# Twenty-four products of the identity between the last scatter and the last down products of a mixture-of-experts kernel

## The edit

In the last step's down products TensorE now waits first for the activations (`t_evac`), and then issues six products of the identity in front of the wait for each of the four experts' down pieces, 24 in all. They are issued whether or not the piece is there already.

```diff
             def last_down():
 
                 n, items = NSTEPS - 1, ITEMS_OF[NSTEPS - 1]
+                pe.wait_ge(t_evac, n + 1)
                 for item in range(items):
+                    keep_busy(6)
                     part_loaded(pe, EXPERT_NO[n, item], 2)
-                pe.wait_ge(t_evac, n + 1)
                 tiles = [dn_tile(EXPERT_NO[n, item]) for item in range(items)]
```

## What the kernel has to compute

```python
def _moe(h, w_router, router_bias, w_expert_gate_up, w_expert_down, w_shared_gate_up, w_shared_down):
    ...
    combine = jnp.sum(jax.nn.one_hot(ei, N_EXPERTS, dtype=jnp.float32) * w[..., None], axis=1)
    gu = jnp.einsum('td,edf->etf', t, w_expert_gate_up)
    g, u = jnp.split(gu, 2, axis=-1)
    act = jax.nn.silu(g) * u * combine.T[:, :, None]
    routed = jnp.einsum('etf,efd->td', act, w_expert_down)
    sg, su = jnp.split(t @ w_shared_gate_up, 2, axis=-1)
    shared = (jax.nn.silu(sg) * su) @ w_shared_down
    return (routed + shared).astype(jnp.float32).reshape(bsz, length, d)

    # the rest of the layer, and the final norm
    xf = xf + gate2 * _moe(...)
    y = _rmsnorm(xf, final_norm_g)
```

## Where the time went without the edit

| | before |
|---|---|
| time, median of 3 runs (lowest to highest) | 809.54 us (809.45 to 810.4) |
| time of the profiled execution, its span | 810.74 us, 808.9 us |
| TensorE busy | 771.5 us, 95% of the span |
| VectorE busy | 374.3 us, 46% |
| ScalarE busy | 239.8 us, 30% |
| granted TensorE clock, mean of the span | 0.987 |
| DMA, mean over the span | 352 GB/s |

### Profiler output for the unedited kernel

One profiled execution on the slowest core, in us unless ns is written; L12 is line 12 of the kernel. 1 busy time (PEld: TensorE's weight loads), 2 busy tenths in 40 slices (PEclk: granted clock), 3 DMA queues, 4 the chain that ended last, 5 costly groups with the idle time before them and its releaser, 6 DMA issues.

```text
span 808.9 us, 13210 instructions
## 1 busy us (share of the span) xinstructions
PE 771.5 (95%) x5450; PEld 526.4 (65%) x5450; DVE 374.3 (46%) x765; ACT 239.8 (30%) x427; POOL 22.4 (3%) x22
## 2 busy tenths in 40 slices
PE   5999999999999999999999899799999999989994
PEld 3689897899999999955455344364564764544542
DVE  1267999889998666463222211122222111221214
ACT  3254747354354444131111111111111101211111
POOL 1000010100100100200000000000000000000000
PEclk9999999999999999999999999899999999999998
DMA  9999798633634299799999999999999999999995
GB/s 354 408 399 343 282 396 306 207 105 105 201 113 155 107 333 409 307 410 424 365 425 426 427 431 428 428 428 435 427 428 425 432 428 430 427 429 430 425 422 217
DMA packets 63342, 284.73 MB, mean 352 GB/s; under 512 B 4880, under 2 KB 7216, under 8 KB 43568
## 3 DMA queue, kind: packets, MB, share of 16 engines
q1 hardware_dynamic: 62848, 282.67, 86.6%
q10 hardware_dynamic: 432, 1.18, 0.4%
HBM read 280.67 MB, written 3.16 MB: 351 GB/s over the span
## 4 chain that ended last, share of the span: by engine, by line
PE 75%; DMA 14%; DVE 5%; SPq 3%; issue 1%; ACT 1%; POOL 0%; DVEq 0%; POOLq 0%; ACTq 0%
PE bank L2291 18%; DMA slot_pair<-in_w_expert_gate_up 10%; PE bank L2351 8%; PE bank L1837 6%; PE bank L1839 5%; PE bank L1842 5%; PE bank L2197 4%; PE bank L2169 4%; DMA slot_dn<-in_w_expert_down 3%; PE bank L1786 3%; SPq L663 3%; PE bank L1859 2%; PE bank L1861 2%; PE bank L1863 2%; PE bank L1934 2%; PE bank L1823 2%
## 5 line engine op out<-in xcount | busy, mean ns | idle before, releaser
L2291 PE MATMUL bank<-slot_pair,xg 128*32 128x512 f32 (+2 forms) x1040 | 190.0, 613 | 10.2 <-DMA slot_pair<-in_w_expert_gate_up 10.2
L2291 PEld LDWEIGHTS bank<-slot_pair,xg 128*32 128x32 f32 (+2 forms) x1040 | 61.9, 129 | 131.0 <-issue 116.0
L2351 PE MATMUL bank<-slot_dn,act_t 128*64 128x512 f32 (+2 forms) x488 | 91.2, 596 | 4.7 <-ACT act_t L1059 4.7
L1625 DVE SCALAR_TENSOR_TENSOR act_r<-bank,w_slot,sil 128x256 f32<-128x256 f32 x26 | 12.6, 484 | 172.6 <-ACT sil L1057 172.6
L1639 DVE TENSOR_TENSOR y_lo<-bank,y_hi 128x512 fp32r<-128x512 f32 x52 | 36.0, 692 | 68.6 <-ACT y_hi L1072 68.6
L1057 ACT ACTIVATE sil<-bank 128x256 f32<-128x256 f32 x26 | 10.0, 385 | 187.6 <-PE bank L2291 187.6
L1173 DVE TENSOR_TENSOR ring_lo<-ring,ring_hi 128x1024 fp32r<-128x1024 f32 x44 | 52.9, 1219 | 15.6 <-ACT ring_hi L838 15.5
L2351 PEld LDWEIGHTS bank<-slot_dn,act_t 128*64 128x64 f32 (+2 forms) x488 | 29.4, 127 | 47.2 <-issue 46.4
L1072 ACT ACTIVATE y_hi<-bank 128x512 fp32r<-128x512 f32 x52 | 31.1, 597 | 91.9 <-PE bank L2351 84.6
L1234 DVE SCALAR_TENSOR_TENSOR conv<-upad,dw,conv 128x256 f32<-128x256 f32 x120 | 52.8, 513 | 0.0
L838 ACT ACTIVATE ring_hi<-ring 128x1024 fp32r<-128x1024 f32 x44 | 44.7, 1059 | 24.5 <-PE bank L1863 19.0
(11 more groups left out here) (324 smaller groups left out, 1174.5 us busy)
## 6 DMA issues: line engine op xcount, KB each, us to landing
slot_pair<-in_w_expert_gate_up SPq DMA_DIRECT2D x39, 2048.0 KB, 27.2
slot_dn<-in_w_expert_down SPq DMA_DIRECT2D x62, 1024.0 KB, 26.6
slot_pair<-in_w_expert_gate_up SPq DMA_DIRECT2D x50, 1024.0 KB, 12.2
ring<-in_w_in SPq DMA_DIRECT2D x15, 2048.0 KB, 11.2
ring<-in_w_ada SPq DMA_DIRECT2D x12, 2048.0 KB, 10.6
ring<-in_w_proj_hgrn SPq DMA_DIRECT2D x2, 2048.0 KB, 8.0
ring<-in_w_out SPq DMA_DIRECT2D x2, 2048.0 KB, 10.8
ring<-in_w_proj_conv SPq DMA_DIRECT2D x1, 2048.0 KB, 8.7
```

The lines of the kernel that those rows point to most:

```text
L2291: ins = mm(bank[2 + b][row:row + width, :], xg[:, k, c:c + width], w[:, k % 4, :], start=(k == 0), stop=(k == KD - 1))
L2351: ins = mm(out[row:row + width, :], act_t[:, c, row:row + width], weights[item][:, c, h * 512:(h + 1) * 512], start=(c == 0), stop=(c == 1))
```

## Expected

TensorE, working in order, was taken to hold up all that follows the last down products: 3.48 us later start less 1.65 us faster clock gives 1.83 us; 809.54 + 1.83 = 811.4 us, range 810.5 to 812.3.

## Timing with the edit

About level: a run takes 0.27% more time than it did.

| | before | after |
|---|---|---|
| time, median of 10 executions each, taken side by side (lowest to highest) | 810.11 us (809.22 to 811.13) | 812.47 us (811.14 to 813.54) |
| ratio after to before, 95% interval | | 1.0027 (1.0017 to 1.0037) |
| time of the profiled execution, its span | 810.74 us, 808.9 us | 811.23 us, 809.4 us |
| TensorE matmul instructions (a product of the identity is two) | 5450 | 5498 |
| granted TensorE clock, mean of the span | 0.987 | 0.991 |

The kernel is slower by 2.4 us by the medians, by 2.2 us (1.4 to 3.0) by the ratio. The two profiled executions are only 0.5 us apart, because the one of after came to its last step earlier: its first spare product of the gate and up wait starts at 776.80, that of before at 777.88. So the last step has to be compared from a common mark, and not by the spans.

A forecast was written before the change was run, and what follows sets the result against it.

The forecast's parts named there:

- two terms: Last step's down products on TensorE: they start 3.48 us later and run 1.65 us faster, 1.83 us net.
- Price of a product, 0.239 us, and 5.74 us for 24.: Identity products before the last down products: 0.239 us each, as in an earlier wait at full clock; 24 take 5.74 us.
- The down products start 3.48 us later.: Last step: the 24 spare products end at 794.28, so the down products start there instead of at 790.80.
- The spare products hold the clock up and give back 1.65 us.: Gap before the last down products: filling it avoids the 0.50 clock that slows four groups, giving back 1.65 us.
- All that follows moves along whole.: After the down products: result split, scatter, sum, norm and stores wait for them and shift by the full 1.83 us.
- Moving the wait for the activations ahead is free.: Before the last down products: the moved wait costs nothing, as the activations are copied before the scatter ends.

## Looking back

### Why the direction was right, and where its steps missed

The forecast was 811.4 us, 1.83 us slower, in a range of 810.5 to 812.3 us, from a kernel of 809.54 us. Measured were 812.47 us against 810.11 us: 2.4 us slower by the medians, 2.2 us (1.4 to 3.0) by the ratio. The direction holds, and the forecast difference lies inside the interval, somewhat low. The median itself lies 0.2 us above the range, the kernel before having come out 0.6 us higher in the longer measurement. That the difference came out so near is in part luck: one of its two terms was wrong for most of the profiled executions, and errors of the other sign made up for part of it.

The main cause of the slowdown: TensorE works through its products in order, and 24 products of the identity take longer than the wait that they stand in. In the profile after they took 5.36 us of the chain, while the wait of the kernel before was 1.7 to 2.2 us in four profiles, so the last down products began over 3 us later (5.68 us behind the last scatter product instead of 2.50). With 48 products in the same place the kernel took 816.99 us (ratio 1.0083, 1.0063 to 1.0103) and the chain held 5.36 us more; with 8, which take 1.95 us and fit into the wait, 810.02 us (ratio 1.0002, 0.9991 to 1.0013). It is the number of the products that costs, and only what reaches past the wait.

Step by step:

- **Price of a product, 0.239 us, and 5.74 us for 24.** Right, a little high. They took 5.45 us from the start of the first of them to the first down product (787.46 to 792.91), 0.227 us each.
- **The down products start 3.48 us later.** Right in kind, 0.3 us high: 3.18 us in the two profiles.
- **The spare products hold the clock up and give back 1.65 us.** This is the step that failed. Between the two profiles it looks true: the granted clock was 0.50 before and 1.00 after, and 24 down instructions took 4.44 us and then 2.76. But the low clock belonged to that one execution. Three further profiles of the unchanged kernel, and one with the wait moved and no spare product, had gaps of 1.55 to 2.18 us and a clock of 1.00 behind them, 0.43 us for a group of four. In such an execution there is nothing to give back. With 8 products in the gap, which fitted into it and had the clock at 1.00 behind them, the kernel took 810.02 us against 810.07 (ratio 1.0002, 0.9991 to 1.0013), and not the 1.6 us less that this step asks for. The Trainium skill, "TensorE: Matmul & The Clock Gate", section "What's actually happening", calls the number of matmuls that run before the clock rises at a kernel's start run-variable, as the activity is watched free of the program. The profiles here show the like for a fall in the middle of a kernel: about the same gap (2.10, 2.13 and 2.18 us) was followed by 0.50 once and by 1.00 twice.
- **All that follows moves along whole.** Right for the execution of the forecast, where the transposes of the residual followed the last scatter without a pause (798.61). Not right for the others: there TensorE waited 0.9 us for the residual's landing, and that transfer, not the down products, was on the chain that ended last. This takes 0.5 us off the price (VectorE waited 0.47 to 0.49 us behind the transposes), and it would have taken off the gain as well: where the clock fell, the residual had landed at 782.51 + 15.3 = 797.8 us, and in the other profiles the addition of the residual starts 0.8 us after this landing. With the clock held up it could so have started at about 798.6 instead of 799.88 us, which is 1.3 of the 1.65 us, an estimate.
- **Moving the wait for the activations ahead is free.** No run contradicts it: moved alone, the kernel took 810.07 us, ratio 1.0001 (0.9991 to 1.0010).

Put together, from the first spare product of the gate and up wait to the addition of the residual it was 23.57 us after, 22.00 us before where the clock fell, and 20.97, 21.06 and 20.50 us in the three further executions. So the change costs 1.57 us against the one and 2.5 to 3.1 us against the others; the mean over the four is 2.4 us, as the medians differ. With four profiles, one of which shows the fall, and one profile of the kernel after, this agreement is no proof of the share of the executions in which the clock falls. The mean granted clocks of 23 timed executions of the kernel before fit a share of about three in ten: 7 of them were at 0.987 or below, and none of 26 with 8, 24 or 48 spare products was. With such a share the 8 products should have won about 0.3 x 1.3 = 0.4 us, an estimate, which their interval (0.7 us faster to 1.1 us slower) neither shows nor excludes. The forecast took one execution for the kernel and so forecast its 1.8 us. The error in the sum was smaller than the error in the step, since the missed clock (1.65 us too much given back) is partly offset by the wait for the residual (0.5 us) and by the slightly cheaper products (3.18 us later instead of 3.48).

What stays open: what decides whether the clock falls in this gap. The length of the gap does not (2.10 us with the fall, 2.13 and 2.18 us without). Shortly ahead of it the profile with the fall had one longer pause than the others, 0.75 us in front of the spare products of the gate and up wait against at most 0.41 us; no run tests whether that matters. Nor does a run load the residual earlier, which would show how much of the end it holds.

### What to carry to other kernels

Spare products in front of a wait cost nothing only as far as they end before what is waited for lands: here 8 products (1.95 us) fitted into a wait of about 2 us and changed nothing measurable, while 24 (5.45 us) cost 2.4 us. Before a low clock in one profile is charged to the path, read a second and a third profile of the same kernel, and ask what else lands next on the path; here the load of the residual landed close behind: it would have kept back about a quarter of the gain where the clock fell, and it hid 0.5 us of the price where the clock stayed up. And compare profiles from a common mark shortly ahead of the change: the spans here differed by 0.5 us where the stretch that the change touches differed by 1.57.

### What the runs showed of the hardware that was not expected

- The granted clock behind nearly the same idle gap of TensorE differs between executions: 2.1 us idle and then 0.50 for over 3 us in one, 2.13 and 2.18 us idle and 1.00 throughout in two others of the same kernel. The mean over the whole execution varies too: 0.984 to 0.993 in 23 of the kernel before.
- Products of the identity that stand in an idle gap come at 0.223 us each in a long row (48 in 10.72 us of the chain) at a granted clock of 1.00, and the transfers beside them run on at 409 to 429 GB/s between 788 and 794 us; one execution without them had 408 to 434 GB/s there.
